# The last down projection with both activation parts in one product of 512 columns

**Trace summary.** The page is one execution under the profiler, slowest core; times in us unless marked ns, Lnnn a source line. Parts: engine busy times, 40 slices in busy tenths (PEclk is TensorE's granted clock), DMA queues, the critical chain, the costliest instruction groups (busy, mean ns, idle before and its releaser), DMA issues.

```text
span 1366.7 us, 26805 instructions
## 1 busy us (share of the span) xinstructions
PE 1353.4 (99%) x11002; PEld 1327.8 (97%) x11002; DVE 901.7 (66%) x1374; ACT 662.8 (48%) x962; POOL 13.5 (1%) x27
## 2 busy tenths in 40 slices
PE   9999999999999999999999999999999999999997
PEld 9999999999999999999999999999999999999997
DVE  6666548768666548666548997866655767777543
ACT  5443535446444535434545666644445545644332
POOL 0000000000000000000000000000001000000000
PEclk9999999999999999999999999999999999999999
DMA  8555553334545533545553323455655513455550
GB/s 296 176 183 196 206 184 139 139 131 148 185 167 205 200 135 122 187 159 214 188 193 119 124 93 124 155 184 184 242 179 192 201 62 124 155 185 184 185 186 31
DMA packets 30271, 227.68 MB, mean 167 GB/s; under 512 B 3472, under 2 KB 4944, under 8 KB 6384
## 3 DMA queue, kind: packets, MB, share of 16 engines
q1 hardware_dynamic: 28912, 224.14, 46.2%
q0 software_dynamic: 720, 1.82, 0.4%
q10 hardware_dynamic: 560, 0.61, 0.2%
HBM read 225.49 MB, written 1.06 MB: 166 GB/s over the span
## 4 chain that ended last, share of the span: by engine, by line
PE 93%; DVE 4%; ACT 1%; issue 1%; DVEq 0%; POOL 0%; ACTq 0%; POOLq 0%
PE ps L1926 26%; PE ps L1928 26%; PE ps L1927 26%; PE ps L1968 1%; PE ps L2008 1%; PE ps L1963 1%; PE ps L1996 1%; PE ps L1964 1%; PE ps L1994 1%; PE ps L1942 1%; PE ps L2249 1%; PE ps L2496 1%; PE ps L1974 0%; PE ps L2497 0%; PE ps L2498 0%
## 5 line engine op out<-in xcount | busy, mean ns | idle before, releaser
L554 ACT ACTIVATE w_hi<-w_raw 128x2048 fp32r<-128x2048 f32 (+2 forms) x175 | 374.1, 2138 | 376.3 <-PE ps L1928 362.3
L1926 PE MATMUL ps<-x_hi,w_hi 128*128 128x272 f32 (+1 forms) x1920 | 552.5, 288 | 0.1
L1928 PE MATMUL ps<-x_hi,w_lo 128*128 128x272 f32 (+1 forms) x1920 | 549.3, 286 | 0.0
L1927 PE MATMUL ps<-x_lo,w_hi 128*128 128x272 f32 (+1 forms) x1920 | 547.7, 285 | 0.0
L1093 DVE TENSOR_TENSOR w_lo<-w_raw,w_hi 128x2048 fp32r<-128x2048 f32 (+2 forms) x163 | 413.1, 2534 | 199.5 <-ACT w_hi L554 199.4
L1926 PEld LDWEIGHTS ps<-x_hi,w_hi 128*128 128x128 f32 x1920 | 361.8, 188 | 4.4 <-issue 3.3
L1928 PEld LDWEIGHTS ps<-x_hi,w_lo 128*128 128x128 f32 x1920 | 361.9, 188 | 0.0
L1927 PEld LDWEIGHTS ps<-x_lo,w_hi 128*128 128x128 f32 x1920 | 361.6, 188 | 0.1
L1926 PE MATMUL ps<-hid_hi,w_hi 128*128 128x272 f32 (+1 forms) x960 | 274.3, 286 | 0.2 <-DVE w_lo L1093 0.2
L1928 PE MATMUL ps<-hid_hi,w_lo 128*128 128x272 f32 (+1 forms) x960 | 273.6, 285 | 0.0
L1927 PE MATMUL ps<-hid_lo,w_hi 128*128 128x272 f32 (+1 forms) x960 | 272.8, 284 | 0.0
(11 more groups left out here) (338 smaller groups left out, 1531.6 us busy)
## 6 DMA issues: line engine op xcount, KB each, us to landing
w_raw<-w_gu SPq DMA_DIRECT2D x86, 1024.0 KB, 4.9
w_raw<-w_dn SPq DMA_DIRECT2D x32, 1408.0 KB, 6.0
w_raw<-w_ff SPq DMA_DIRECT2D x32, 1024.0 KB, 4.9
w_raw<-w_conv_in SPq DMA_DIRECT2D x8, 1536.0 KB, 6.2
w_raw<-w_qkv SPq DMA_DIRECT2D x8, 1536.0 KB, 6.2
w_raw<-w_mix_in SPq DMA_DIRECT2D x8, 1536.0 KB, 6.3
w_raw<-w_conv_out SPq DMA_DIRECT2D x4, 1024.0 KB, 5.0
w_raw<-w_attn_out SPq DMA_DIRECT2D x4, 1024.0 KB, 4.9
```

Source lines behind the costliest of these rows:

```text
L554: act.activation(w_hi[j % SPLIT][:, 0:width], w_raw[j][:, 0:width], ACT.Copy).then_inc(hi_ready, 1)
L1926: pe.matmul(out_ap, w_hi[slot][:, cols], hi(k), start=first, stop=False)
L1927: pe.matmul(out_ap, w_hi[slot][:, cols], lo(k), start=False, stop=False)
L1928: mm = pe.matmul(out_ap, w_lo[slot][:, cols], hi(k), start=False, stop=last)
```

**Timings so far.**

- time, median of 3 runs: 1368.18 us (1367.94 to 1368.23)
- profiled execution, span from its first to its last instruction: 1366.7 us
- median of the runs less that span: 1.5 us
- PE busy: 1353.4 us, 99% of the span
- VectorE, ScalarE busy: 66%, 48%
- dn3 on PE: 985.84 to 1048.26 us after the start of the span

**Reference program.**

```python
def swiglu(h, w_gu, w_down):
    g, u = jnp.split(h @ w_gu, 2, axis=-1)
    return (jax.nn.silu(g) * u) @ w_down          # 2816 -> 1024

f = swiglu(rms_norm(h, ln_ffn2[i, 0]), ffn2_w_gu[i], ffn2_w_down[i])
h = h + 0.5 * rms_norm(f, ln_ffn2[i, 1])
```

**Patch.** In dn3 alone, blocks 0 to 6 get another order of products. The high and low hidden parts lie in one tile (`hid_parts`, at the same places as the two tiles before), and one matmul of 512 columns multiplies a high weight tile by both parts: the high part's sum goes into columns 0 to 255 of the bank, the low part's sum into columns 256 to 511. All 22 of these come first; then, behind the wait for the low weights, 22 matmuls of 256 columns of low weights by high parts, added to the first half. DVE then copies the second half out of PSUM (into a `scaled` tile), adds it to the first half in PSUM (`f_joined`), and goes on with the low part of block i + 2 and the square. ACT makes the high part of block i + 2 ahead of the square and the copy. PE waits for the high weights only at the head of a block, in block 0 also for `gu_scaled` of the last but one gated block. Block 7 and the three other down projections are as before. `x_hi` and `x_lo` become parts of one tile too, which changes no instruction.

```diff
-            hid_hi = sb("hid_hi", [P, KF2 * SEQ], F32R, at=s)
-            hid_lo = sb("hid_lo", [P, KF2 * SEQ], F32R, at=s)
+            hid_parts = sb("hid_parts", [P, 2, KF2 * SEQ], F32R, at=s)
+            hid_hi, hid_lo = hid_parts[:, 0, :], hid_parts[:, 1, :]
...
+            def out_joined(name, u, gain, next_gain):                       # ScalarE
+                for i in range(DN_N - 1):
+                    next_hi(name, DN_N, i, i)
+                    act.wait_ge(f_joined, i + 1)
+                    act.wait_ge(sumsq_ready, KD * u + i)
+                    act.activation(square[i % 2][:, META:T], ps[:, i % 4, 0:SEQ], ACT.Square).then_inc(f_sq_ready, 1)
+                    g = par[:, COL[gain] + i:COL[gain] + i + 1]
+                    act.activation(fx[:, i, META:T], ps[:, i % 4, 0:SEQ], ACT.Copy, scale=g).then_inc(f_ready, 1)
+                    if i == 1:
+                        parts_apart(u, META, next_gain)
+                act.wait_ge(block_used, FIRST[name] + DN_N)
+                take_out(u, KD - 1, (KD - 1) % 4, META, gain)
...
+            def out_joined(name, u, next_gain):                             # VectorE
...
+                for i in range(DN_N - 1):
+                    both, other = ps[:, i % 4, 0:SEQ], scaled[i % 2][:, META:T]
+                    dve.wait_ge(block_used, FIRST[name] + i + 1)
+                    dve.tensor_copy(other, ps[:, i % 4, SEQ:2 * SEQ]).then_inc(f_copied, 1)
+                    dve.wait_ge(f_copied, i + 1)
+                    dve.tensor_tensor(both, other, both, ALU.add).then_inc(f_joined, 1)
+                    next_lo(name, DN_N, i, i)
+                    add_square(u, i, i % 2, META)
+                    if i == 1:
+                        lows_apart(u, META, next_gain)
...
+            def paired_product(bank, slot, t0, tiles, pair, n, before=None):  # TensorE
+                both = ps[:, bank, :].rearrange("p (a s) -> p a s", a=2)
+                tile_at = lambda k: slice((t0 + k) * P, (t0 + k + 1) * P)
+                pe.wait_ge(hi_ready, n + 1)
+                for k in range(tiles):
+                    if before:
+                        before(k)
+                    pe.matmul(both, w_hi[slot][:, tile_at(k)], pair(k), start=k == 0, stop=False)
+                pe.wait_ge(lo_ready, n + 1)
+                for k in range(tiles):
+                    mm = pe.matmul(both[:, 0, :], w_lo[slot][:, tile_at(k)], pair(k)[:, 0, :], start=False, stop=k == tiles - 1)
+                return mm
...
+                def step_joined(i):
+                    if i == 0:
+                        pe.wait_ge(gu_scaled, GU_CREDIT + 2 * KF * (f + 1) - 2)
+                    pe.wait_ge(f_ready, i + (KD * u + 1))
+                    before = (lambda k: pe.wait_ge(hid_lo_ready, KF * f + k + 1) if k >= KF - 4 else None) if i == 0 else None
+                    paired_product(i % 4, i % 2, 0, KF, lambda k: hid_parts[:, :, k * T + META:(k + 1) * T], n0 + i, before=before)\
+                        .then_inc(block_used, 1)
+
+                if f == 3:
+                    for i in range(DN_N - 1):
+                        step_joined(i)
+                    step(DN_N - 1, (DN_N - 1) % 4)
+                else:
+                    loop(pe, DN_N, step)
```

More of the change, by code:

```diff
@@ L157, in two_blocks @@
         w_lo = [sb(f"w_lo{i}", [P, SLOT], F32R) for i in range(SPLIT)]
-        x_hi = sb("x_hi", [P, KD, T], F32R)
-        x_lo = sb("x_lo", [P, KD, T], F32R)
+        x_parts_of = sb("x_parts_of", [P, 2, KD, T], F32R)
+        x_hi, x_lo = x_parts_of[:, 0, :, :], x_parts_of[:, 1, :, :]
         fx = sb("fx", [P, KD, T])
@@ L296, in two_blocks @@
             sem("hid_lo_ready"))
+        f_copied, f_joined = sem("f_copied"), sem("f_joined")
         f_sq_ready, f_ready, sumsq_ready = sem("f_sq_ready"), sem("f_ready"), sem("sumsq_ready")
@@ L1043, in _ @@
                     act.preload_act_table(ACT.Abs_reciprocal_sqrt)
-                    out_projection(f"dn{f}", DN_N, 1, u, c0, post, gains[u])
+                    if f == 3:
+                        out_joined("dn3", u, post, gains[u])
+                    else:
+                        out_projection(f"dn{f}", DN_N, 1, u, c0, post, gains[u])
                 elif kind == "conv":
@@ L1361, in out_projection @@
                     add_square(u, m, m % 2, c0)
+            def out_joined(name, u, next_gain):
+                dve.wait_ge(h_ready, KD * u)
+                dve.wait_ge(hid_lo_ready, 1)
+                dve.memset(sumsq[:, :], 0.0).then_inc(sumsq_ready, 1)
+                for i in range(DN_N - 1):
[8 more added lines that the diff above has]
+                        lows_apart(u, META, next_gain)
             def convolution():
@@ L1866, in _ @@
                     hidden(f"gu{f}", f, c0)
-                    out_projection(f"dn{f}", DN_N, 1, u, c0, gains[u])
+                    if f == 3:
+                        out_joined("dn3", u, gains[u])
+                    else:
+                        out_projection(f"dn{f}", DN_N, 1, u, c0, gains[u])
                 elif kind == "conv":
@@ L2088, in step @@
                     product(ps[:, j, c0:T], j % 2, 0, KF, hi, lo, before=before).then_inc(block_used, 1)
-                loop(pe, DN_N, step)
+                def step_joined(i):
[5 more added lines that the diff above has]
+                        .then_inc(block_used, 1)
+                if f == 3:
+                    for i in range(DN_N - 1):
+                        step_joined(i)
+                    step(DN_N - 1, (DN_N - 1) % 4)
+                else:
+                    loop(pe, DN_N, step)
             def keep_warm(u):
```

**Forecast.** PE was taken to bound the kernel, busy for 99% of the span. Block 0's +2.27 and blocks 1 to 6's -1.41 gave +0.86 us on 1368.18, so 1369.0 us, range 1367.3 to 1371.2.

**Outcome.** The kernel needs nearly the same time, 0.18% more.

The changed kernel takes 1370.62 us (median of 18 runs, 1369.51 to 1372.69) where the kernel before takes 1368.18 (18 runs, 1367.87 to 1368.64): a ratio of 1.0018, 95% interval 1.0012 to 1.0025, +2.4 us. It is slower by a little less than 0.2%, inside the stated range and 1.6 us above the stated value. The spread is worth a look before any profile. The kernel before stays within 0.8 us; the changed one has two levels.

The account below looks back on a forecast made before the run.

Parts of the forecast that it names:

- the two waits: dn3 block 0: PE stands at tile 20 until 991.84 and at tile 21 until 993.09 for low hidden parts.
- The step's +2.27: dn3 block 0: with PE's waits for low hidden parts, block 1 starts at 996.02 in place of 993.75, +2.27 us.
- The term: dn3 blocks 1 to 6: a 512 column product takes 0.2253, not 0.2360, saving 1.41 us in all.
- priced as a rival: 512 column product in dn3: time besides columns grows in proportion to them, 0.2360, nothing saved; 1370.5 us, chance 0.23.
- the second rival: 512 column products in dn3: rest in proportion to columns, or pieces read as two products; nothing saved, 1370.5 us, chance 0.23.
- The third rival: dn3 block 0: PE's clock falls in the pauses, costing 2.5 us more; +3.4, 1371.5 us, chance 0.10.
- the prediction's own signs of being wrong: dn3: no block 0 pause, paired products at 0.216 or 0.236, clock under 1.00 after pauses, or PE waiting for `sumsq`.
- what was costed at nothing: dn3: VectorE's 7 copies and adds, 1.1 us per block, and ScalarE's new wait are covered by PE's work.

Follow-up runs that it names:

- warm_pause: The changed kernel with 20 added products into an idle bank ahead of block 0's two waits; 1369.96 us, ratio to the kernel before 1.0012.
- late_tiles: The changed kernel, but in block 0 the last four tiles come behind the low-weight products of the others; 1367.54 us, ratio to before 0.9994.
- one_piece: The changed kernel with high weights multiplying 512 neighbouring columns of x_hi in place of both hidden parts, outputs not the reference's; one run, 1369.76 us.

**Why the prediction held, and where it was off.**

**Right: what bounds, and where the change is decided.** PE's order sets the end, and block 0 decides the sign. The prediction named the two waits, their cause (VectorE makes block 1's low weights first) and their length, 1.5 and 1.0 us of standing; the profile shows 1.54 and 0.75 of idle. (The 0.75 counts from the end of tile 20's record; from start to start tiles 20 and 21 are 1.24 apart, where the prediction has 991.84 and 993.09, 1.25.) The step's +2.27 measures +2.20 in warm_pause, where the clock stays up. late_tiles shows the cause by taking the pause away: 1369.71, the change's lower level, becomes 1367.54.

**Off in size: the 512 column product.** The term was 132 x (0.2360 - 0.2253) = -1.41. Measured, the product takes 0.2317, so the term is 132 x 0.0043 = -0.57. The step that failed is the reading of the 11 to 13 ns that a float32r product shows besides its columns as an amount that comes once per product. Of 0.2317 the columns at 2.4 per ns are 0.2133, and 0.018 remain, neither the 0.012 of one product nor the 0.023 of two. The growth from 256 to 272 columns, which the prediction saw and priced as a rival, pointed the right way. one_piece rules out the two places in memory as the reason. With 0.2317 the forecast would have been +2.27 - 0.57 = +1.7, 1369.9, which is the lower level (1369.71) within 0.2. The measured 1370.62 lies next to the second rival's 1370.5, but not by its mechanism: that rival saves nothing, and the blocks take 7.69 and not 7.79.

**Off in chance: the clock.** The third rival had 0.10; by the granted clock of each run it came in 9 runs of 18, and it puts the median between the levels. A granted clock under 1.00 after the pauses was among the prediction's own signs of being wrong, and the profiled run shows it. Its price was given as 2.5 us, by the kernel's first products; the two levels are 2.0 apart, and in the profiled run 1.3 can be counted in block 0's products. The argument against it was one pause of 1.28 us that left the clock alone. But that pause has denser work right behind it (1.80 of the next 2.00 us, below), while here a single product stands between two pauses. One pause that was survived says little about two. No run tests whether this is what makes the difference, and nine runs and one_piece keep the clock through both pauses.

```profile
859.00:861.00 2.00, 1.80 (x15) 1.71 (x15) 2.00 (x7) 1.51 (x5) 0.00 (x0) 1.00 0.25 98
```

The outcome as a whole, +2.4, is thus no plain case of the forecast: it is the forecast's mechanism with less than half the saving (0.57 of 1.41), and in half the runs the third rival on top. That the median falls inside the stated range is in part luck: no run lies between 1370.20 and 1371.04, and eight of the 18 lie above the range's upper end, 1371.2.

**Right: what was costed at nothing.** PE has no wait in dn3 but the two of block 0; some 6.3 us more of VectorE in the joins change nothing.

**One sentence was wrong:** that all 22 low-weight products need nothing that is late. Tile 21's needs that tile's high hidden part, which ScalarE finishes only just before VectorE begins the low one at 992.26. late_tiles puts whole tiles behind, with all their products, and keeps one step of 0.37.

**Not settled.** What makes some runs keep the clock through the same two pauses was not tried; neither was the source of the 18 ns.

**What to carry to other kernels.**

When products are put in another order, list for each operand when it becomes ready and when the new order reaches it: a wait with 0.3 us to spare in the old order is a pause of 2 us in the new, and everything behind it stands too, needed or not. Tiles whose operands are made last belong last, with all their products. A wider product with the same columns saves only what a product costs besides them, here 4.3 ns of 236, so measure that at the new width before the order is built around it; and where the spread of the runs widens, look at the clock run by run before the median is explained.

**What the runs showed of the hardware.**

A float32r product takes 0.118 us from start to start at 256 columns, 0.126 at 272 and 0.232 at 512, at a granted clock of 1.00: from 256 to 512 a column costs 0.44 ns. A record of plain float32 takes 0.43 us at 512 columns, 0.84 ns a column, or twice 0.42. The Trainium skill, "TensorE: Matmul & The Clock Gate", section "Back-to-back issue gap", gives N/2.4 + 2.5 ns as the warm gap of an isolated matmul; worked out from it, an estimate for 512 columns is 215.8 ns. The measured 232 decides.

In the profiled run of the change the clock fell to its half level, 1.2 GHz, around two pauses of PE of 1.54 and 0.75 us with one product between them. Over the 18 runs the granted clock is 0.996 or 0.997 in 9 and 0.998 or 0.999 in 9; one_piece shows a run of the same two pauses in which it stays at 1.00. With 20 needless products in the pauses it was 0.998 or 0.999 in all 11 runs. The Trainium skill, "TensorE: Matmul & The Clock Gate", section "What's actually happening", calls the throttled clock the default state, from which activity releases the engine. These runs agree as far as they go: the clock fell where PE had little to do, and not where the pauses were filled.
